# PEER queries computed head by head, their last weight pieces moved in among the first expert tiles

## The reference, cut to what the change touches

The program is a two-layer decoder trunk for 256 tokens of width 1024. Each layer ends in the PEER feed-forward below: eight heads score 2x128 keys, choose 16 experts per token and head out of 16384, and each chosen expert's two rows are fetched. The mixer and the cross-attention ahead of it are not changed.

## Time and profile before

| what | value |
| --- | --- |
| median of three runs | 2076.89 us |
| profiled execution, its own time | 2076.43 us |
| its span in the trace | 2074.6 us |
| busy: TensorE, VectorE, ScalarE, GpSimd | 1712.9, 1408.0, 906.1, 642.2 us |
| gathers (queue q0) | 536.90 MB in 512 tiles, 62.5% of the 16 engines' span |
| weights and the rest (queue q1) | 132.12 MB, 16.9% |
| expert matmuls, L690 | 954.4 us busy, 610 ns each, x2048 |
| dots, L1196 | 627.7 us busy, 1226 ns each, x512 |
| low parts, L717 | 313.3 us busy, 690 ns each, x464 |
| high parts, L1261 | 290.5 us busy, 631 ns each, x464 |
| GpSimd arithmetic, L1527 | 128x2 and smaller forms, 976 ns each, x13 |
| the chain that ended last | 42% TensorE, 33% DMA (32% of it the gathers), 13% VectorE |

### The profile page before, as it was taken

The page is one execution under the profiler, slowest core; times in us unless marked ns, Lnnn a source line. Parts: engine busy times, 40 slices in busy tenths (PEclk is TensorE's granted clock), DMA queues, the critical chain, the costliest instruction groups (busy, mean ns, idle before and its releaser), DMA issues.

```text
span 2074.6 us, 23473 instructions
## 1 busy us (share of the span) xinstructions
PE 1712.9 (83%) x6332; PEld 1031.9 (50%) x6336; DVE 1408.0 (68%) x3153; ACT 906.1 (44%) x2237; POOL 642.2 (31%) x529
## 2 busy tenths in 40 slices
PE   8999999977777687777799999998777777777775
PEld 6787988732222232222277879886322222322222
DVE  5578655766776676677666786467677677767766
ACT  5565555433334334333365655554333433433332
POOL 0000000255544455455300000003454544545452
PEclk9999999999999999999999999999999999999999
DMA  7444443699999999999954435347999999999996
GB/s 278 163 183 163 163 183 122 243 418 422 422 422 422 422 396 422 422 422 422 422 216 159 169 146 202 139 163 306 421 422 422 422 422 399 423 422 422 422 422 284
DMA packets 85102, 670.81 MB, mean 323 GB/s; under 512 B 9904, under 2 KB 10032, under 8 KB 11312
## 3 DMA queue, kind: packets, MB, share of 16 engines
q0 software_dynamic: 73728, 536.90, 62.5%
q1 hardware_dynamic: 11168, 132.12, 16.9%
q10 hardware_dynamic: 144, 0.98, 0.1%
HBM read 668.92 MB, written 1.05 MB: 323 GB/s over the span
## 4 chain that ended last, share of the span: by engine, by line
PE 42%; DMA 33%; DVE 13%; issue 5%; ACT 4%; DVEq 1%; ACTq 1%; POOL 0%; POOLq 0%; SPq 0%
DMA arena<-experts,expert 32%; PE pair L690 9%; DVE arena L1196 7%; PE mm L422 7%; PE mm L425 7%; PE mm L426 7%; PE mm L448 3%; PE mm L452 3%; PE mm L453 3%; ACT arena L1515 1%; DVE top_ix L830 1%; ACT weight L1509 1%; PE mm L640 1%; PE pair L618 1%; PE mm L660 1%
## 5 line engine op out<-in xcount | busy, mean ns | idle before, releaser
L690 PE MATMUL pair<-arena 128*128 128x512 f32 x2048 | 954.4, 610 | 315.8 <-ACT arena L1515 315.6
L1196 DVE CUSTOM_DVE_ANT_0 arena<-arena 128x1024 f32<-128x1024 f32 x512 | 627.7, 1226 | 342.7 <-DMA arena<-experts,expert 305.4
L1550 POOL DMA_INDIRECT arena<-experts,expert x512 | 629.3, 1229 | 708.3 <-PE pair L690 565.2
L690 PEld LDWEIGHTS pair<-arena 128*128 128x128 f32 x2048 | 372.7, 191 | 896.2 <-ACT arena L1515 518.9
L717 DVE TENSOR_TENSOR w_lo<-panels,w_hi 128x512 fp32r<-128x512 f32 x464 | 313.3, 690 | 200.4 <-ACT w_hi L1261 198.6
L1261 ACT ACTIVATE w_hi<-panels 128x512 fp32r<-128x512 f32 x464 | 290.5, 631 | 274.5 <-PE mm L422 202.8
L1505 ACT ACTIVATE gelu<-dots 128x2 f32<-128x2 f32 x256 | 52.1, 204 | 745.3 <-DVE dots L1196 745.3
L1527 POOL TENSOR_TENSOR rstd<-var,half 128x2 f32<-128x2 f32 (+2 forms) x13 | 12.7, 976 | 716.4 <-DVE var L709 436.7
L422 PE MATMUL mm<-w_hi,act_hi 128*128 128x512 f32 x512 | 203.5, 397 | 0.0
L425 PE MATMUL mm<-w_lo,act_hi 128*128 128x512 f32 x512 | 201.2, 393 | 0.0
L426 PE MATMUL mm<-w_hi,act_lo 128*128 128x512 f32 x512 | 201.0, 393 | 0.0
(11 more groups left out here) (177 smaller groups left out, 1536.5 us busy)
## 6 DMA issues: line engine op xcount, KB each, us to landing
panels<-stream SPq DMA_DIRECT2D x56, 2048.0 KB, 7.8
arena<-experts,expert POOLq DMA_INDIRECT x512, 12.0
panels<-stream SPq DMA_DIRECT2D x4, 1024.0 KB, 7.3
params<-params_in SPq DMA_DIRECT2D x2, 1728.0 KB, 17.4
arena<-mem_in SPq DMA_DIRECT2D x2, 1024.0 KB, 10.4
arena<-keys_in SPq DMA_DIRECT2D x2, 1024.0 KB, 10.9
x<-x_in SPq DMA_DIRECT2D x1, 1024.0 KB, 5.4
out<-xn SPq DMA_DIRECT2D x2, 512.0 KB, 2.7
```

The source lines that it names most:

```text
L690: ins = e.matmul(pair[:, h * BW:(h + 1) * BW], diag[:, j % SLOTS, :], tiles[j % SLOTS][:, D + h * BW:D + (h + 1) * BW], start=False, stop= ...
L1196: ins = e.tensor_tensor_reduce(products, x_now, tiles[j % SLOTS][:, 0:D], 1.0, 0.0, ALU.mult, ALU.add, dots[:, s, j:j + 1])
L1550: e.indirect_dma_start(tiles[j % SLOTS], None, experts, bass.IndirectOffsetOnAxis(expert[:, s, j:j + 1], 0)) \
```

```diff
-        + [f"{kind}{i}" for q in range(4) for kind, i in (("pq", 2 * q), ("pq", 2 * q + 1), ("sc", q), ("sc", 4 + q))])
+        + [f"{kind}{h}" for h in range(8) for kind in ("pq", "sc")])
...
+FIRST = 2
+FIRST_TILES = FIRST * TOPK
+QUARTERS = 4
+HEAD_PIECES = HEADS * QUARTERS
+STRAIGHT = 18
+LO_FIRST, LO_COUNT = 8, 6
+LO_AT = PQ_PANEL * PIECES + LO_FIRST
...
+def first_slot(n):
+    return (n - 24) % 7 if n < FIRST_TILES - 1 else 7
...
-        tiles = [cols(2048 * i, 2048) for i in range(5)] + [cols(A0 + 2048 * i, 2048) for i in range(2)] \
-            + [cols(2048 * 5, 2048)]
+        tiles = [cols(2048 * i, 2048) for i in range(5)] + [cols(W0, 2048), cols(W0 + 2048, 2048), cols(A0, 2048)]
         keys = cols(2048 * 5, 2048)
-        peer_qT = cols(W0, 4096).rearrange("p (h t) -> p h t", h=2 * HEADS)
-        products = cols(W0 + 4096, 1024)
-        x_now = cols(W0 + 5120, 1024)
+        peer_qT = cols(W0 + 4096, 2048).rearrange("p (r n) -> p r n", r=4)
         diag = cols(W0 + 6144, 1024).rearrange("p (s n) -> p s n", s=SLOTS)
...
+        sums = [pair[:, :], banks[:, 2 * BW:4 * BW]]
...
+        def head_panel(t):
+            h, c = t // QUARTERS, 2 * (t % QUARTERS)
+            rows = panels[:, (PQ_PANEL + h // 2) % PSLOTS, :].rearrange("p (c n) -> p c n", c=KC)
+            return rows[:, c:c + 2, (h % 2) * T:(h % 2 + 1) * T]
...
+                def head_piece(t):
+                    h, quarter = t // QUARTERS, t % QUARTERS
+                    wh, wl = piece(l, PQ_PANEL + h // 2, QUARTERS * (h % 2) + quarter)
+                    if quarter == 0:
+                        queries[h] = open_unit(l, f"pq{h}")
+                    for cc in range(2):
+                        c = 2 * quarter + cc
+                        wait_turned(l, None if h else "nF", c)
+                        for j in range(2):
+                            o = queries[h][:, j * T:(j + 1) * T]
+                            w = slice(cc * T + j * P, cc * T + (j + 1) * P)
+                            ins = e.matmul(o, wh[:, w], act_hi[:, c, :], start=c == 0 and j == 0, stop=False,
+                                           skip_group_check=True)
+                            if cc == 0 and j == 0:
+                                ins.then_inc(piece_started, 1)
+                            e.matmul(o, wh[:, w], act_lo[:, c, :], start=False, stop=False, skip_group_check=True)
+                            ins = e.matmul(o, wl[:, w], act_hi[:, c, :], start=False, stop=c == KC - 1,
+                                           skip_group_check=True)
+                    if quarter == QUARTERS - 1:
+                        ins.then_inc(proj_done, 1)
+                def head_scores(h):
+                    ps = open_unit(l, f"sc{h}")
+                    if h == 0:
+                        e.wait_ge(keys_in_s, l * 16 + 16)
+                    wait_proj_out(e, l, f"pq{h}")
+                    for b in range(NB):
+                        for p in range(2):
+                            o = (2 * b + p) * NK
+                            ins = e.matmul(ps[:, o:o + NK], peer_qT[:, h % 4, p * T + b * P:p * T + (b + 1) * P],
+                                           keys[:, (2 * h + p) * NK:(2 * h + p + 1) * NK], start=True, stop=True)
                     ins.then_inc(proj_done, 1)
...
+                for t in range(STRAIGHT):
+                    head_piece(t)
+                    if t and t % QUARTERS == 0:
+                        head_scores(t // QUARTERS - 1)
+                open_sums(0)
+                for g in range(FIRST_TILES // GROUP):
+                    for n in range(GROUP * g, GROUP * (g + 1)):
+                        expert_tile(0, n // TOPK, n % TOPK, first_slot(n))
+                    t = STRAIGHT + g
+                    if t < HEAD_PIECES:
+                        head_piece(t)
+                    if t % QUARTERS == 0:
+                        head_scores(t // QUARTERS - 1)
...
-                rests(l, PQ_PANEL + 1, 0, 4)
+                head_rests(l, 5, LO_FIRST)
+                e.tensor_copy(base[:, :], const("expert_base")[:, l:l + 1])
+                def ffn_rows(b):
+                    e.scalar_tensor_tensor(xn[:, b, :], x[:, b, :], rstd[:, 2, b:b + 1], par("g_ffn_row"), ALU.mult,
+                                           ALU.mult)
+                e.wait_ge(rstd_ready, l * ROOTS + 6)
+                ffn_rows(0)
                 wait_proj_out(e, l, "sc0")
                 top_halves(0)
-                rests(l, PQ_PANEL + 1, 4, 6)
                 top_halves_rest()
-                rests(l, PQ_PANEL + 1, 6, 8)
                 top_halves_second()
-                rests(l, PQ_PANEL + 2, 0, 2)
                 top_pairs(0)
-                rests(l, PQ_PANEL + 2, 2, 4)
                 top_pairs_second(0)
-                rests(l, PQ_PANEL + 2, 4, 6)
                 top_lookup()
-                rests(l, PQ_PANEL + 2, 6, 7)
                 top_experts(0)
-                rests(l, PQ_PANEL + 2, 7, 8)
-                rests(l, PQ_PANEL + 3, 0, 8)
+                head_rests(l, LO_FIRST + LO_COUNT, STRAIGHT - 1)
+                ffn_rows(1)
+                e.memset(scores[:, STEPS:TOPS, :], 0.0)
+                e.drain()
+                e.sem_inc(params_free, 1)
+                head_rests(l, STRAIGHT - 1, STRAIGHT)
                 head_gates(l, 0, 0)
+                head_rests(l, STRAIGHT, STRAIGHT + 2)
...
+                for n in range(FIRST_TILES):
+                    i, j = n // TOPK, n % TOPK
+                    expert_dot(0, i, i, j, first_slot(n), sum(first_slot(m) == first_slot(n) for m in range(n + 1)))
+                    next_step(i, i, j, i + 1)
+                    g = n // GROUP
+                    if n % GROUP == GROUP - 1 and g == 0:
+                        head_rests(l, STRAIGHT + 2, STRAIGHT + 3)
+                    if n % GROUP == GROUP - 1 and g >= 2 and STRAIGHT + 1 + g < HEAD_PIECES:
+                        head_rests(l, STRAIGHT + 1 + g, STRAIGHT + 2 + g)
...
+                for h in range(4):
+                    if h == 2:
                         gate_exps(l, 0, 0)
+                    queries_out(h)
+                    head_highs(l, 4 * h + 7, 4 * h + 8)
+                    scores_out(h)
+                    head_highs(l, 4 * h + 8, min(4 * h + 11, STRAIGHT + 3))
...
+                for g in range(FIRST_TILES // GROUP):
+                    i = g // (TOPK // GROUP)
+                    expert_group(i, i, g % (TOPK // GROUP), held=GROUP * g >= SLOTS)
+                    t = STRAIGHT + g
+                    if (t - 1) % QUARTERS == 0 and t // QUARTERS > 4:
+                        scores_out(t // QUARTERS - 1)
+                    if t % QUARTERS == 0:
+                        queries_out(t // QUARTERS - 1)
+                    if t + 3 < HEAD_PIECES:
+                        head_highs(l, t + 3, t + 4)
...
+                for t in range(LO_FIRST, LO_FIRST + LO_COUNT):
+                    n = PQ_PANEL * PIECES + t
+                    e.wait_ge(w_hi_ready, l * SPLITS + n + 1)
+                    e.tensor_tensor(w_lo[:, n % WSLOTS, :].rearrange("p (c n) -> p c n", c=2), head_panel(t),
+                                    w_hi[:, n % WSLOTS, :].bitcast(F32).rearrange("p (c n) -> p c n", c=2),
+                                    ALU.subtract).then_inc(w_lo_pool, 1)
+                def gather(s, j, slot):
+                    e.nop(nofuse=True)
+                    e.indirect_dma_start(tiles[slot], None, experts,
+                                         bass.IndirectOffsetOnAxis(expert[:, s, j:j + 1], 0)).then_inc(got[slot], 16)
+                for n in range(FIRST_TILES):
+                    i, j = n // TOPK, n % TOPK
+                    if j == 0:
+                        e.wait_ge(expert_ready, l * TOPS + i + 1)
+                        e.nop(nofuse=True)
+                    if first_slot(n) == 7:
+                        wait_proj_done(e, l, "pq7")
+                    elif n >= 7:
+                        e.wait_ge(tile_used, l * TILES + n - 6)
+                    gather(i, j, first_slot(n))
...
```

More of the change, by code:

```diff
@@ L97 @@
 TOPS = STEPS + 1
+FIRST = 2
[7 more added lines that the diff above has]
+    return (n - 24) % 7 if n < FIRST_TILES - 1 else 7
+FIRST_USES = [sum(first_slot(n) == s for n in range(FIRST_TILES)) for s in range(SLOTS)]
+SLOT_USES = [u + (TILES - FIRST_TILES) // SLOTS for u in FIRST_USES]
 def trunk(nc, x_in, mem_in, pos_in, stream, keys_in, params_in, consts_in, g_final, experts, out):
@@ L233, in trunk @@
         w_lo_ready = sem("w_lo_ready")
+        w_lo_pool = sem("w_lo_pool")
         piece_started = sem("piece_started")
@@ L343, in _ @@
                 e.wait_ge(params_free, l + 1)
-                e.wait_ge(tile_used, l * TILES + SLOTS - 4)
+                if l:
+                    e.wait_ge(tile_used, l * TILES - 4)
                 load_params(l, 0, GAIN_COLS, gains_in_s)
                 for k in range(PANELS):
```

(170 more changed lines are left out.)

70 lines of the change are left out of this document (17 added, 53 removed).

## The result

Seven executions of the changed kernel took 2082.26 to 2090.14 us, median 2087.66 us; seven of the kernel before, measured beside it, had a median of 2077.97 us. The ratio is 1.0042 with a 95% interval of 1.0026 to 1.0058, so the kernel became slower by about 9 us. The profiled execution took 2087.66 us, with a span of 2085.9 us against 2074.6 us.

What follows compares the result with a forecast made beforehand. DMA was taken to bound the kernel where the change acts. Gains of about 20 and 16 us by layer plus 3 us a layer sum to 42; less 2 to 4 us a layer, about 36 stay: 2041 us, from 2026 to 2060.

Steps and rivals of the forecast that it cites:

- a layer's stage is set by the DMA, 2.48 us a tile: Expert tiles: DMA at 422 GB/s bounds them, 2.48 us a tile, 636 us for a layer's 256 tiles.
- the overload term: First 32 tiles: TensorE needs 5.2 us against 4.97 us of DMA a pair; with scores and late gather, 2 to 4 us a layer lost.
- gathers start near 363 us, 17 us earlier: Layer 1: head 0's scores out near 353 us, then selection; gathers start near 363 us, against 379.8 us before.
- Selection: Ahead of layer 1's gathers: selection on VectorE, now unbroken, needs 8 to 10 us.
- GpSimd's six subtractions: During selection: each stays below 2 us, which hides behind the selection.
- The rival that I named: First 16 groups: dots, diagonals, piece and splits run one after another, 7.7 us a group, 44 us a layer lost; slower 0.04.
- The late gather of tile 31: First 32 tiles: counted with TensorE's overload and the scores, together giving back 2 to 4 us a layer.
- the two accumulators give back 3 us a layer: Each layer: separate accumulators give back 3 us.
- a shorter ramp: Start of layer 1's gathers: ramp costs 2 us, a panel 5; steady rate in effect at 370 instead of 390 us.

## Why the prediction was wrong

The forecast was 2041 us (2026 to 2060), 36 us faster; the kernel became about 9 us slower, at 2087.66 against 2077.97 us.

**The main cause.** The change moves 14 query pieces (each two row chunks of one head's weights) in among the first 32 expert tiles of each layer, and in doing so makes two waits that hold the gathers back. With both taken away, and all else of the change left in, the kernel took 2059.11 us against 2074.59 us before on that chip (ratio 0.9919), while the changed kernel is at 1.0042, which would be 2083.3 us there; the two waits thus cost about 24 us, and turned a gain of 15.5 us into a loss of 9 us. One is a ring of two engines' orders: ScalarE makes the high part of a later piece, which waits for TensorE to begin the piece behind this group, ahead of the next group's diagonals, for which TensorE waits. A group of two tiles and a piece took 5.66 us; with the high part one group later, and no other edit, it took 4.87 us and the kernel 2074.21 us. The other is the eighth slot: tile 31 may not be fetched before the last query piece is done, GpSimd stood 10.19 us for it, and all gathers behind it stood too. With tile 31 in a free half of the panel buffer, and no other edit, the kernel took 2074.15 us.

**That a layer's stage is set by the DMA, 2.48 us a tile** held for the kernel before, and for the tiles behind the first forty of the kernel after (423 GB/s from 480 to 500 us). It did not hold between 400 and 480 us, where the rate was 378, 300, 362 and 276 GB/s; the sum had the stage at the full rate there but for the overload term below.

**That gathers start near 363 us, 17 us earlier**, was nearly right: 366.2 us, 13.6 us earlier in layer 1 and, counted from the last transposes ahead of the queries, 13.2 us in layer 2 (23.9 against 37.1 us). Selection was put at 8 to 10 us and took 12.6 us. About 3 us of that are three small VectorE instructions that took 1.40, 1.16 and 1.28 us where the same ones took 0.40, 0.17 and 0.17 us before. Each ended within 0.3 us behind the end of a subtraction of GpSimd (357.02, 358.50 and 362.38 us). In the changed kernel, the last line GpSimd's:

```profile
355.91 1.40 DVE L911 TENSOR_TENSOR arena<-top 128x256 f32<-128x256 f32 x1
357.38 1.16 DVE L917 CAST top_ixf<-top_ix 128x32 f32<-128x32 uint32 x1
...
361.13 1.28 DVE L931 TENSOR_SCALAR pos_ab<-pos 128x16 uint32<-128x16 uint32 x1
...
357.23 1.27 POOL L1657 TENSOR_TENSOR w_lo<-panels,w_hi 128x512 fp32r<-128x512 f32 x1 [0.21 <-ACT w_hi L1370]
```

The Trainium skill says on "SBUF — State Buffer", section "SBUF: two separate sides", that a VectorE instruction in a two-port mode, or with two inputs in SBUF, and a GpSimd instruction share one pair of ports under an exclusive lock, held for a whole instruction by whichever starts first. The trace agrees: the three end with GpSimd's subtractions, and each is longer by 1.0 to 1.1 us, less than one subtraction (1.27 us).

**That GpSimd's six subtractions stay below 2 us each** was right: three in a row took 3.80 us. That they hide behind the selection was not: by the ends in the trace, they lengthened it by about 3 us.

**That the overload of the first 32 tiles, with the scores and the late gather, costs 2 to 4 us a layer** was the step that failed. I had summed TensorE's work, 3.71 us for two tiles and 1.5 us for a piece, and set 5.2 us against 4.97 us of DMA. The work was even less, 4.87 us. But the sum of one engine's work is not the time of a group when another engine's order ties the two together: it was 5.66 us. From gather 0 to gather 96 layer 1 took 15.3 us and layer 2 21.0 us more than before, against the 13 us of the earlier start. With both waits taken away these gathers took 243.5 and 249.4 us, so the waits are 15.4 and 13.0 us of it. The rival that I named, everything in a group one after another at 7.7 us and 44 us lost a layer, was the right kind of failure, at a third to a half of its size.

**The late gather of tile 31** was put inside those 2 to 4 us. It held GpSimd for 10.19 us, and from gather 30 to gather 36 there were 17.3 us, against 12.9 us without the wait. What I missed is that GpSimd issues in order: one gather that waits closes the DMA for every slot that comes free behind it; six gathers then followed with 0.30 us between them. And the last piece is late because the pieces were stretched over the tiles: with all pieces ahead of the tiles, gather 36 came 12.6 us behind gather 30.

**That the two accumulators give back 3 us a layer** was mis-sized. From tile 127 to tile 140 the dots took 32.3 us against 34.0 us in layer 1, which is 1.7 us. And it was more than lost elsewhere: gather 96 to 240, with that gain in it, took 0.6 and 1.5 us longer than before.

**What is left of the forecast.** Even without the two waits the kernel gained 15.5 us (11 to 23) and not 36. The early start was kept in layer 1 (243.5 us for 96 tiles against 243.6) but not in layer 2 (249.4 against 241.4 us), and the 3 us that the forecast took in layer 1 from a shorter ramp did not come. In layer 1 of the kernel without the two waits TensorE was busy without a break from 400 to 440 us. In the changed kernel TensorE had stood 9.48 us in layer 1 and 11.44 us in layer 2 ahead of the first tile (9.36 and 11.64 us with the two waits gone), with a granted clock of 0.83 and 0.69 in the windows around; the first eight matmuls took 5.65 and 6.49 us where eight take 3.70 at full clock. What the 8 us of layer 2 are due to was not tried and stays open.

The rest of the change was put at no cost, and this failed too: with all query pieces ahead of the first tile, so with neither wait but with the seven early slots, the two accumulators, the dots written over the tile and the steps written out, the kernel was at a ratio of 1.0043 to the kernel before, though its first tile was multiplied no later (59.0 against 59.3 us behind the last transposes). Which of these parts costs the 9 us was not tried and stays open.

## What to carry to other kernels

When work of one kind is laid in between work of another, check the order on every engine, not the sum on one: an instruction that prepares something three steps ahead must not stand in front of what the next step needs, if it waits for an engine that itself needs that step. Here one place later in ScalarE's order was worth about 9 us alone, and 15 us (by four executions) beside the other mend. An in-order queue that feeds a saturated DMA should not meet a late wait while slots are free: put the late buffer elsewhere, or its tile later. And fetching earlier gains nothing unless the first use, which frees the slot, comes earlier too; with all pieces ahead the gathers started just as early and the kernel was at a ratio of 1.0043 to the kernel before.

## What was not expected of the hardware

- A small VectorE instruction of 0.17 us took 1.16 to 1.28 us beside GpSimd's subtraction of 1.27 us, and a 128x256 addition 1.40 for 0.40 us, while a MAX8 pair at 354.80 us, inside the three subtractions from 353.22 to 357.02 us, kept its 0.49 us.
- The DMA share can be near full with the rate well below: 0.99 at 378 GB/s and 0.98 at 362 GB/s, against 1.01 at 422.
- Behind TensorE's idle stretches of 9.48 and 11.44 us eight 128x512 matmuls took 5.65 and 6.49 us, not 3.70 us; the granted clock of the two windows of 20 us was 0.83 and 0.69 of full speed, and in shorter ones it was at the lower of the two levels of 1.2 and 2.4 GHz: 0.50 from 380 to 384 and from 1412 to 1420 us. The kernel before has such a dip too, behind only 2.96 us of idle time: 0.53 from 404 to 408 us, so the long idle stretch is not shown to be what it takes.
- In the changed kernel some steps of 16 tiles are longer than the 39.8 us that nearly all took before: in layer 1 from gather 48, 128, 160 and 176 they took 40.2, 40.8, 40.8 and 40.4 us (from gather 144, between them, 39.1 us), and with all pieces ahead the one from gather 160 took 40.9 us. On VectorE these steps are written out one by one or are the first round of a loop, and the new kernel has more such steps. Whether this is the loading of code was not tried and stays open; from gather 96 to 240 the whole difference is 0.6 and 1.5 us a layer.
